# Reordering the S5 layer's block pipeline: state inputs behind the projection, re-laid loads ahead of sends

**Profile.** One profiled execution on the slowest core, in us unless ns is written; L12 is line 12 of the kernel. 1 busy time (PEld: TensorE's weight loads), 2 busy tenths in 40 slices (PEclk: granted clock), 3 DMA queues, 4 the chain that ended last, 5 costly groups with the idle time before them and its releaser, 6 DMA issues. The chain is left out here.

```text
span 3004.7 us, 53821 instructions
## 1 busy us (share of the span) xinstructions
PE 2900.0 (97%) x19328; PEld 2722.0 (91%) x19328; DVE 1858.4 (62%) x3538; ACT 986.8 (33%) x1688; POOL 364.9 (12%) x389
## 2 busy tenths in 40 slices
PE   8989899999988999999999989989989999999998
PEld 5656699999978999999999988979989999999998
DVE  3446577777755666655666667853356666666665
ACT  3457555555543322222222232221132222222221
POOL 1005000000000000000000056730000000000000
PEclk9999999999988999999999998989999999999999
DMA  3010032222211211111111042352111111111111
GB/s 114 31 22 37 27 87 76 73 74 79 76 57 30 61 43 42 43 47 42 42 44 54 31 146 61 88 151 65 54 52 54 43 42 49 42 47 50 42 35 71
DMA packets 262266, 174.43 MB, mean 58 GB/s; under 512 B 77977, under 2 KB 247658, under 8 KB 261818
## 3 DMA queue, kind: packets, MB, share of 16 engines
q1 hardware_dynamic: 261882, 171.85, 19.4%
q10 hardware_dynamic: 192, 0.13, 0.0%
HBM read 149.49 MB, written 22.29 MB: 57 GB/s over the span
## 5 line engine op out<-in xcount | busy, mean ns | idle before, releaser
L1708 PE MATMUL f_up<-h_hi,f_wu_hi 128*128 128x352 f32 x2112 | 459.7, 326 | 16.8 <-DVE h_lo L2211 15.2
L1708 PE MATMUL f_up<-h_hi,f_wu_lo 128*128 128x352 f32 x2112 | 456.9, 324 | 0.0
L1708 PE MATMUL f_up<-h_lo,f_wu_hi 128*128 128x352 f32 x2112 | 456.5, 324 | 0.0
L1708 PEld LDWEIGHTS f_up<-h_hi,f_wu_hi 128*128 128x128 f32 x2112 | 361.1, 190 | 18.0 <-issue 15.7
L1708 PEld LDWEIGHTS f_up<-h_hi,f_wu_lo 128*128 128x128 f32 x2112 | 364.1, 189 | 0.0
L1708 PEld LDWEIGHTS f_up<-h_lo,f_wu_hi 128*128 128x128 f32 x2112 | 360.5, 189 | 0.0
L2124 ACT ACTIVATE f_conv<-f_u_row,f_taps 128x1056 f32<-128x1056 f32 x88 | 111.8, 1270 | 754.5 <-DVE f_u_row L2241 754.5
L2310 DVE TENSOR_TENSOR resid<-resid,f_down 128x352 f32<-128x352 f32 x528 | 271.2, 519 | 110.0 <-PE f_down L2070 108.1
L2070 PE MATMUL f_down<-f_a_hi,f_wd_hi 128*128 (+1 forms) x960 | 317.1, 330 | 7.6 <-DVE resid L2310 6.7
L2070 PE MATMUL f_down<-f_a_hi,f_wd_lo 128*128 (+1 forms) x960 | 309.6, 322 | 0.0
L2070 PE MATMUL f_down<-f_a_lo,f_wd_hi 128*128 (+1 forms) x960 | 309.2, 322 | 0.0
(11 more groups left out here) (436 smaller groups left out, 5517.4 us busy)
## 6 DMA issues: line engine op xcount, KB each, us to landing
f_wu<-ffn_w_up SPq DMA_DIRECT2D x86, 512.0 KB, 3.7
ca_cache<-cache_ckv SPq DMA_DIRECT2D x256, 128.0 KB, 2.0
raw<-ffn_w_down SPq DMA_DIRECT2D x44, 512.0 KB, 4.0
raw<-ssm_w_out SPq DMA_DIRECT2D x16, 512.0 KB, 3.9
s_spill<-resid SPq DMA_DIRECT2D x8, 528.0 KB, 10.3
s_u<-sm_ut SPq DMA_DIRECT2D x8, 528.0 KB, 2.7
resid<-s_spill SPq DMA_DIRECT2D x8, 528.0 KB, 8.4
pj_xb<-x_prompt SPq DMA_DIRECT2D x8, 512.0 KB, 3.2
```

The lines of the kernel that those rows point to most:

```text
L1708: mm = nc.tensor.matmul(out(c), w, x(c), start=(first and n == 0), stop=(last and n == 2))
```

**Starting point.**

| | before |
|---|---|
| median of 3 runs | 3010.31 us (3005.57 to 3016.41) |
| profiled execution | 3006.48 us, span 3004.7 us |
| PE / PEld busy | 2900.0 us (97%) / 2722.0 us (91%) |
| DVE / ACT / POOL busy | 1858.4 us (62%) / 986.8 us (33%) / 364.9 us (12%) |
| mean granted TensorE clock | 0.98 |

**Task.**

```python
def s5_mixer(h, s0_re, s0_im, w_in, log_dt, a_re, a_im, b_re, b_im, c_re, c_im, d_skip, w_out):
    u = (h @ w_in).astype(f32).reshape(bsz, t, N_GROUPS, SSM_GROUP)
    ...
    xr = jnp.einsum('btgc,gpc->btgp', u, bbr)
    xi = jnp.einsum('btgc,gpc->btgp', u, bbi)
    ...
    _, _, sr, si = lax.associative_scan(combine, (a_r, a_i, xr, xi), axis=1)
    y = (jnp.einsum('gcp,btgp->btgc', c_re.astype(f32), sr)
         - jnp.einsum('gcp,btgp->btgc', c_im.astype(f32), si)
         + d_skip.astype(f32).reshape(N_GROUPS, SSM_GROUP) * u)
    y = jax.nn.gelu(y.reshape(bsz, t, D_SSM)).astype(h.dtype)
    g = y @ w_out
    out = g[..., :D_MODEL] * jax.nn.sigmoid(g[..., D_MODEL:])
    return out, sr[:, -1].astype(s0_re.dtype), si[:, -1].astype(s0_im.dtype)
```

**Change tried.** On SyncE load_u(i) is issued ahead of send_y(i-2). On TensorE state_inputs(i-1) stands straight behind project(i), ahead of group_outputs(i-2); its wait on gelu_done is one block shorter, and group_outputs(m) waits for v_kept m+2 ahead of the corner groups for all m up to KT-2, where only m = KT-2 waited before. The last state inputs stand ahead of the first gate part, and the gate parts are cut otherwise. On ScalarE and VectorE the first re-laid outputs (y_high, y_low) are taken later, behind the pass's tables and rotations.

```diff
--- before.py
+++ after.py
@@ -2684,9 +2684,9 @@
                     load_y(4)
                     send_y(i - LAG_Y)
                 else:
+                    load_u(i)
                     if there(i - LAG_Y):
                         send_y(i - LAG_Y)
-                    load_u(i)
                 if i == KT - 2:
                     load_y(0)
                     load_y(1)
@@ -2847,7 +2847,8 @@
                     pe.wait_ge(inv_done, NCH)
                 else:
                     pe.wait_ge(v_kept, m)
-                    pe.wait_ge(gelu_done, Y_PARTS * min(m, KT - 2))
+                    if m >= 2:
+                        pe.wait_ge(gelu_done, Y_PARTS * (m - 1))
                 for x in range(PK):
                     for n in range(2):
                         for a in range(2):
@@ -2881,8 +2882,8 @@
                             mm = carried(x, a, n)
                             if x == GPB - 1 and n == 1:
                                 mm.then_inc(y_done, 1)
-                if m == KT - 2:
-                    pe.wait_ge(v_kept, KT)
+                if m <= KT - 2:
+                    pe.wait_ge(v_kept, m + 2)
                 for a in range(2):
                     if a == 1:
                         pe.wait_ge(y_half, m + 1)
@@ -2920,19 +2921,20 @@
 
             for i in range(KT):
                 project(i)
+                if there(i - LAG_V):
+                    state_inputs(i - LAG_V)
                 if there(i - LAG_Y):
                     group_outputs(i - LAG_Y)
                 turn_gains(i)
                 if there(i - LAG_V):
-                    state_inputs(i - LAG_V)
                     shift_responses(i - LAG_V)
-            gate(0, 0, 4)
             state_inputs(KT - 1)
+            gate(0, 0, 2)
             group_outputs(KT - 2)
-            gate(0, 4, 5)
+            gate(0, 2, 4)
             shift_responses(KT - 1)
             group_outputs(KT - 1)
-            gate(0, 5, 6)
+            gate(0, 4, 6)
             pe.wait_ge(v_kept, KT)
             pe.wait_ge(gelu_done, Y_PARTS * KT)
             gate(1, 0, 6)
@@ -3040,8 +3042,6 @@
                 nc.scalar.activation(h_hi[:, k, :], y_raw[k % SLOTS], ACT.Copy).then_inc(y_hi_done, 1)
 
             for i in range(KT + 1):
-                if i == KT:
-                    y_high(4)
                 if there(i - LAG_V):
                     put_decay(i - LAG_V)
                     put_first(i - LAG_V)
@@ -3051,11 +3051,11 @@
                         y_high(0)
                         y_high(1)
                     if i == KT:
+                        y_high(2)
+                        y_high(3)
+                        y_high(4)
                         y_high(5)
                     gelu(i - LAG_Y)
-                    if i == KT - 1:
-                        y_high(2)
-                        y_high(3)
                 if there(i):
                     keep_gains(i)
                     keep_responses(i)
@@ -3223,13 +3223,14 @@
                 low(i + 1)
                 if there(i + 1):
                     gains(i + 1)
-                if i == KT - 1:
-                    for k in range(4):
-                        y_low(k)
                 rotate(i - 1)
+            y_low(0)
+            y_low(1)
             skip(KT - 1)
+            y_low(2)
+            y_low(3)
+            rotate(KT - 1)
             y_low(4)
-            rotate(KT - 1)
             y_low(5)
             low(KT + 1)
             y_low(6)
```

**Effect.** The kernel now needs 0.9% more time.

| | before | after |
|---|---|---|
| median | 3010.31 us (5 runs, 3005.57 to 3017.29) | 3035.2 us (5 runs, 3032.4 to 3041.52) |
| profiled execution | 3006.48 us, span 3004.7 us | 3035.76 us, span 3034.0 us |
| PE / DVE / POOL busy | 2900.0 / 1858.4 / 364.9 us | 2918.8 / 1841.1 / 346.4 us |
| mean granted clock | 0.98 | 0.972 |

The ratio of after to before is 1.009 (95% interval 1.0068 to 1.0111): the change costs about 25 us, and the two profiled spans differ by 29.3 us. The instructions are the same; TensorE is busy 18.8 us longer with them, which is already a sign of its clock.

A forecast was written before the change was run, and what follows sets the result against it. TensorE was taken to set the pace, without idle time in a middle block. Starting from 3010 us, 35 us of new idle time plus 20 us for the clock minus 12 us at the end gave 3053 us; predicted 3050 us, 3022 to 3085.

The forecast's parts named there:

- the new wait for the corner: TensorE at the corner before group_outputs' last groups: about 6.9 us per pass for i = 3 to 6; about 35 us idle altogether.
- the 13.6 us that were reckoned: VectorE from the projection's end to the addition freeing the corner: about 14.5 us, less a 0.93 us wait falling away.
- gains at this pace: VectorE's gains at 0.67 us per step, corner wait hidden, only the end's gain left: 2998 us; faster by over 0.3%, 0.09.
- The clock: Matmuls behind the new waits at lower granted clock: up to 8 us more each, 20 us taken of a possible 32.
- The third pass: Pass i = 2, where VectorE is behind: TensorE waits about 10 us for the corner.
- The gain at the end: group_outputs(6) no longer waits 7.1 us and runs at full clock: about 12 us won.

**Why the prediction was right, and which terms were mis-sized.**

**The main cause.** A block's outputs end with two groups in the corner, a PSUM bank that they share with the state inputs of the sampled tokens. The change lets TensorE bring the next block's state inputs into the corner before the last two groups of the older block's outputs are computed there, so these wait in every middle pass for VectorE to read the state inputs. That reading is an addition in VectorE's rotation, which stands behind the evacuation of the projection, two short steps (skip, low) and the gains of the next block. Each of four middle passes (the fourth to the seventh) grew from 25.24 to 34.20 us, 8.96 us. Of this 2.70 us are the wait, and the other 6.26 us are nearly all the clock: behind the wait the matmuls ran at the lower level (1.2 GHz; granted 0.50 from 1900.40 to 1912.80 us, where 2.4 GHz, 1.00, was granted before), the outputs' corner part in 4.09 us instead of 2.37, the turn of the gains in 5.22 instead of 2.80, the responses in 3.76 instead of 2.05, and the projection 0.4 us longer. This order put alone into the old kernel took 3042.91 us; the changed kernel with this order alone undone took 3006.61 us; with the order kept, but VectorE's rotation moved ahead of the gains, so that the addition came in time, it took 3002.82 us, with the full clock and 25.32 us in such a pass. The kernel before took 3007.71 us beside these.

**What held.** The prediction was slower, 3050 us (3022 to 3085), and 3035.2 us was measured. Its mechanism, a new wait for the corner in each pass up to the seventh, with a lower clock behind it and a gain at the end, is what the traces show.

**The wait was over-sized.** The prediction put the new wait for the corner at 6.9 us in a middle pass, 35 us in all; 2.70 us and 16.6 us were measured. It took the gains of VectorE at the 7.7 us that they had before. Of their six steps the first two had taken 0.67 us each, and the other four, beside GpSimd, 1.49 to 1.68 us (timeline of the kernel before):

```profile
1882.24 3.47 POOL L2720 TENSOR_TENSOR resid<-resid 128x512 f32<-128x512 f32 x1
...
1883.30 0.67 DVE L3151 TENSOR_TENSOR sm_g_room<-sm_tables 128x512 f32<-128x512 f32 x1
...
1883.90 0.67 DVE L3152 TENSOR_TENSOR sm_g_room<-sm_tables 128x512 f32<-128x512 f32 x1
...
1884.61 1.65 DVE L3154 TENSOR_TENSOR sm_g_room<-sm_g_room 128x512 f32<-128x512 f32 x1
...
1886.29 1.49 DVE L3151 TENSOR_TENSOR sm_g_room<-sm_tables 128x512 f32<-128x512 f32 x1
...
1887.19 1.55 POOL L2720 TENSOR_TENSOR resid<-sm_tables 128x512 f32<-128x512 f32 x1
1887.70 1.59 DVE L3152 TENSOR_TENSOR sm_g_room<-sm_tables 128x512 f32<-128x512 f32 x1
...
1889.32 1.68 DVE L3154 TENSOR_TENSOR sm_g_room<-sm_g_room 128x512 f32<-128x512 f32 x1
```

In the changed kernel the pass is longer, and GpSimd has ended its tables before the gains begin:

```profile
1886.55 1.30 POOL L2720 TENSOR_TENSOR sm_cl<-resid 128x512 f32<-128x512 f32 x1
1906.71 1.05 POOL L2726 TENSOR_TENSOR resid<-sm_tables 128x512 f32<-128x512 f32 x1 [18.86 <-DVEq L3192]
```

With GpSimd idle from 1887.85 to 1906.71 us all six steps took 0.67 to 0.69 us, 4.1 us in all, and the addition ended 9.4 us after the evacuation began instead of the 13.6 us that were reckoned. The Trainium skill, page SBUF — State Buffer, section "SBUF: two separate sides", says that a VectorE operation with two SBUF inputs and a GpSimd operation that reads SBUF share a pair of ports, and that whichever starts first holds it for its whole instruction while the other waits. The 0.69 us with GpSimd idle and the 1.49 to 1.68 us beside it agree, and so does the 3.47 us of the GpSimd operation under whose time the first two steps took 0.67 us: the others of its line in this pass took 1.05 to 1.57 us, so there it reads as GpSimd's turn to wait. The prediction named gains at this pace as the way to a faster kernel. The pace came about, but the wait did not hide: TensorE comes to the corner 6.7 us after the evacuation begins, so 2.70 us were left.

**The clock was under-sized.** The prediction put up to 8 us of slower matmuls behind each of four waits, 32 us, and took 20 us of it. Each of the four waits lowered the clock, at 6.26 us each: 4 x 6.26 = 25 us. A wait less than half as long as the 5.6 and 7.1 us of the kernel before was enough here. The Trainium skill, page TensorE: Matmul & The Clock Gate, Part 1, says that the array's clock has two levels, that the throttled one is the default and that activity releases it; the two paces of the same matmuls here, 1.97 and 1.09 us, agree with this.

**The third pass cost little.** A wait of about 10 us was predicted there, where VectorE is still behind from the pipeline's start. 5.86 us were measured, and the pass came out only 1.7 us behind the old kernel, because that stretch had a 5.6 us wait and a granted clock of 0.50 before the change as well, and state inputs now fill a part of the wait.

**The gain at the end was over-sized.** 12 us were predicted, because the outputs of the last block but one no longer wait 7.1 us and run at the full clock. At the eighth evacuation the changed kernel is 37.5 us behind (1993.48 against 1955.94 us), at the end of the span 29.3 us, so 8.2 us were won. The old wait of 7.1 us for rotated states, with half clock behind it, is gone, but the last state inputs wait 4.3 us and then take 5.07 us instead of 2.88 us, most of it at the lower clock:

```profile
2011.45 0.70 PE L2857 MATMUL sm_vin<-sm_u,sm_gain_t 128*64 128x128 f32 x4 [4.33 <-issue]
```

The view names no releaser. The load of their re-laid block was still being issued until 2010.0 us, which fits, but no run shows that it is the cause.

The sum from the trace: 4 x 8.96 + 1.7 - 8.2 = 29.3 us, the difference of the two spans. Against the prediction's terms that is 4 x 2.70 + 1.7 = 12.5 us for the new waits (the third pass with all that it cost) instead of 35, 25 us for the clock instead of 20, and 8.2 us for the gain at the end instead of 12. The waits were 22 us too large, and the two other errors happened to take back 9 us of that, so the total looks better than its terms.

**What to carry to other kernels.**

Moving an engine's work ahead of other work that shares a buffer with it can turn a wait that was free into one that the other engine's program order decides: before such a move, add up what stands ahead of the releasing instruction on that other engine, and move the release forward first, as the rotation ahead of the gains did here. Where TensorE sets the pace, price a wait in each pass by the matmuls that run at half clock behind it too, not by its length alone: here 2.70 us of waiting cost 8.96 us. Instruction times taken from a full pipeline can hold contention that goes when the pipeline is stretched: the gains fell from 7.7 to 4.1 us.

**What was not expected of the hardware.**

- A wait of 2.70 us in a stretch otherwise full was followed by half clock in each of four passes, up to the start of the next projection, although TensorE was busy 12.34 of the 12.40 us from 1900.40 to 1912.80 us. In the run where TensorE's turn of the gains stood in the wait (3021.93 us), gaps of 0.71 to 1.49 us, with another of 0.58 us behind the corner part, still had a part of the following matmuls at half speed, and in its eighth pass the 0.58 us alone were followed by responses in 3.40 us at a granted 0.57, while a gap of 1.64 us in the second pass of the kernel before was followed by matmuls at their full pace. The length of a gap alone does not tell which waits cost the clock.
- The same VectorE steps took 0.69 us with GpSimd idle and 1.49 to 1.68 us beside it; where two of them ran first, the GpSimd operation took 3.47 us.
